# A transformer block on one core: loads, squares, splits, staging and transposes put at other places at four hand-overs

## The edit

It acts at four places. At the start the gain of mem is loaded from ScalarE's queue in four quarters, a mem quarter is asked for ahead of each of the first four weight pieces and an x quarter behind each of the next four; the evacuations of the mem quarters, the squares of mem and x and the mean squares of mem stand later in their engines' lists, and the last mem gain earlier. At the gates, the splits of the gate columns stand behind the last rotations, the exponential of lambda ahead of the Gelu, and GpSimd's staging waits for the compressed keys and not for the block sums. At the branches all eight sets of transposes and their evacuations, the second branch's first, stand ahead of the first product. At w_out pieces 4 to 6 of the first tile are asked for behind h and the gain gx instead of ahead of them.

```diff
@@ -399,8 +399,6 @@
 
                 cols = slice(q * NW, (q + 1) * NW)
                 sp.dma_start(mn[:, :, cols], mem_v[:, :, cols]).then_inc(mem_landed[q], 16)
-                if q:
-                    sp.dma_start(gmem[:, cols], norm_mem_g[0][cols].partition_broadcast(P)).then_inc(gmem_landed[q], 16)
 
             def x_quarter(q):
 
@@ -416,14 +414,11 @@
             kv, wi = pieces_of(w_xkv[0]), pieces_of(w_in[0])
             for t in range(2):
                 for n in range(PIECES):
-                    if t == 0 and n in (0, 2, 4):
-                        for q in {0: (0,), 2: (1,), 4: (2, 3)}[n]:
-                            mem_quarter(q)
+                    if t == 0 and n < 4:
+                        mem_quarter(n)
                     load(n, T_KV + t, kv[n][:, :, t * NW:(t + 1) * NW])
-                    if t == 0 and n >= 6:
-                        x_quarter(n - 6)
-                    if t == 1 and n < 2:
-                        x_quarter(n + 2)
+                    if t == 0 and n >= 4:
+                        x_quarter(n - 4)
             with sp.Fori(0, T_CMP + 1 - T_QKV) as i:
                 for n in range(PIECES):
                     load(n, i + T_QKV, wi[n][:, :, bass.ds(i * NW, NW)])
@@ -445,13 +440,14 @@
                 for n in range(PIECES):
                     load(n, i + T_BR, br[n // 4][n % 4][:, :, bass.ds(i * NW, NW)])
             wo = pieces_of(w_out[0])
-            for n in range(PIECES - 1):
+            for n in range(WR):
                 load(n, T_WO, wo[n][:, :, 0:NW])
 
             sp.wait_ge(w_used, T_WO * PIECES + WR)
             sp.dma_start(h[:, :, :], x_v).then_inc(h_landed, 16)
             sp.dma_start(gx, norm_x_g[0].partition_broadcast(P)).then_inc(gx_landed, 16)
-            load(PIECES - 1, T_WO, wo[PIECES - 1][:, :, 0:NW])
+            for n in range(WR, PIECES):
+                load(n, T_WO, wo[n][:, :, 0:NW])
             with sp.Fori(1, N_WO) as i:
                 for n in range(PIECES):
                     load(n, i + T_WO, wo[n][:, :, bass.ds(i * NW, NW)])
@@ -566,7 +562,7 @@
             last.then_inc(cmp_staged, 1)
 
             pool.wait_ge(rope_done, 2)
-            pool.wait_ge(blk_ready, 2)
+            pool.wait_ge(cmp_done, 1)
             with pool.Fori(0, N_G) as g:
                 for j in range(2):
                     pool.wait_ge(dT_ready, g * 2 + j)
@@ -948,16 +944,16 @@
                     PV(5)
 
 
-            def output_transposes(q):
-
-                first = (ZQ, NQ)[q // 2]
-                if q == 0:
+            pe.wait_ge(ev_done, 48 + 1)
+            pe.wait_ge(sc_free, 48 + LAG)
+            for n in range(4):
+                c, hf = n // 2, n % 2
+                transposes(G_OT + n, [(z[:, c, NQ + (4 * hf + t) * P:NQ + (4 * hf + t + 1) * P], t * P) for t in range(4)])
+            for n in range(4):
+                c, hf = n // 2, n % 2
+                if n == 0:
                     pe.wait_ge(subln_done, C * DA_H)
-                    pe.wait_ge(sc_free, 48 + LAG)
-                elif q == 2:
-                    pe.wait_ge(ev_done, 48 + 1)
-                for c in range(C):
-                    transposes(G_OT + 2 * q + c, [(z[:, c, first + (4 * (q % 2) + t) * P:first + (4 * (q % 2) + t + 1) * P], t * P) for t in range(4)])
+                transposes(G_OT + 4 + n, [(z[:, c, ZQ + (4 * hf + t) * P:ZQ + (4 * hf + t + 1) * P], t * P) for t in range(4)])
 
             def branch_part(i, n):
                 if n < 4:
@@ -984,13 +980,10 @@
                     last.then_inc(tp_ready[c], 1)
 
 
-            output_transposes(0)
             for n in range(PIECES):
-                if n % 2 == 0:
-                    quarter_evacuated(G_OT, n // 2)
+                if n in (0, 2):
+                    evacuated(G_OT + 6 + n // 2)
                 branch_part(0, n)
-                if n < 3:
-                    output_transposes(n + 1)
             with pe.Fori(1, N_BR) as i:
                 for n in range(PIECES):
                     if n == MIX_AFTER:
@@ -1317,7 +1310,9 @@
 
                 return cols if n + AHEAD < PIECES else following
 
-            nc.scalar.dma_start(gmem[:, 0:NW], norm_mem_g[0][0:NW].partition_broadcast(P)).then_inc(gmem_landed[0], 16)
+            for q in range(4):
+                cols = slice(q * NW, (q + 1) * NW)
+                nc.scalar.dma_start(gmem[:, cols], norm_mem_g[0][cols].partition_broadcast(P)).then_inc(gmem_landed[q], 16)
             act.wait_ge(consts_ready, 1)
             A(warm[:, :], ident[:, 0:1], ACT.Square)
 
@@ -1358,10 +1353,10 @@
             quarter_hi(G_MEM, 1, orr)
             for k in range(PIECES):
                 hi(k, T_KV)
-                if k in (0, 2):
+                if k in (1, 3):
                     quarter_hi(G_MEM, 2 + k // 2, orr)
-                if k in (3, 4):
-                    squares(k - 3, ssq[:, k - 3:k - 2], mn[:, k - 3, :], square_a)
+                if k in (5, 6):
+                    squares(k - 5, ssq[:, k - 5:k - 4], mn[:, k - 5, :], square_a)
             for c in range(C):
                 copy_acc(c, T_KV, T_KV, stage_a[:, c, :], 0)
             for c in range(C):
@@ -1374,10 +1369,8 @@
                         evac(G_MK + c, kxT[:, :, c * P:(c + 1) * P], four(G_MK + c))
                 if 2 <= k < 6:
                     quarter_hi(G_X, k - 2, xr)
-                if k in (3, 4):
-                    for q in range(4):
-                        act.wait_ge(x_landed[q], 16)
-                    squares(2 + k - 3, ssq[:, 2 + k - 3:3 + k - 3], xn[:, k - 3, :], square_a)
+                if k in (6, 7):
+                    squares(2 + k - 6, ssq[:, 2 + k - 6:3 + k - 6], xn[:, k - 6, :], square_a)
             for c in range(C):
                 copy_acc(c, T_KV + 1, T_KV + 1, vmem[:, c, :], 0)
             act.wait_ge(angle_ready, 1)
@@ -1408,6 +1401,8 @@
             act.sem_inc(acc_free[1], 1)
             act.wait_ge(acc_free[0], T_NG + 2)
             act.sem_inc(act_steps, 1)
+            act.wait_ge(lam_in, 1)
+            A(lamb[:, 2:4], lamb[:, 0:2], ACT.Exp).then_inc(lam_exp, 1)
             for t in range(2):
                 act.wait_ge(hid_ready, t + 1)
                 A(hid[:, t, :], B[5 + t][:, 0:60], ACT.Gelu).then_inc(hid_done, 1)
@@ -1418,8 +1413,6 @@
             act.wait_ge(cmp_ready, 1)
             A(kcT[:, :], B[7][0:64, 0:60], ACT.Copy).then_inc(cmp_done, 1)
             A(vc[:, :], B[7][0:N_CMP, 64:320], ACT.Copy).then_inc(cmp_done, 1)
-            act.wait_ge(lam_in, 1)
-            A(lamb[:, 2:4], lamb[:, 0:2], ACT.Exp).then_inc(lam_exp, 1)
 
             def exps(U, u, nk, x=0):
 
@@ -1488,14 +1481,16 @@
                         acc_wait(c, step + T_BG, step + T_BG)
                         A(gates[:, c, bass.ds(g * 1024 + 512 * j, NW)], B[c], ACT.Tanh, scale=rhalf[:, c:c + 1]).then_inc(acc_free[c], 1)
 
+            for n in range(8):
+                c, hf, first = (n % 4) // 2, n % 2, 8 if n < 4 else 0
+                evac_hi(G_OT + n, H_OT + n, orr[:, 0, first + 4 * hf:first + 4 * hf + 4, c * P:(c + 1) * P])
+
             def mix_hi(i):
                 for c in range(C):
                     act.wait_ge(tp_ready[c], i + (G_MIX // 2 + 1))
                     A(xr[:, 0, bass.ds(i * 4, 4), c * P:(c + 1) * P], four(c), ACT.Copy).then_inc(hi_done, 1)
 
             for n in range(PIECES):
-                if n < 4:
-                    quarter_hi(G_OT, n, orr)
                 hi(n, T_BR)
             with act.Fori(1, N_BR) as i:
                 for n in range(PIECES):
@@ -1769,20 +1764,18 @@
             quarter_lo(G_MEM, H_MEM, orr, 0)
             mem_gain(1)
             lo(-2, 0)
+            quarter_lo(G_MEM, H_MEM, orr, 1)
             lo(-1, 0)
-            quarter_lo(G_MEM, H_MEM, orr, 1)
             mem_gain(2)
+            mem_gain(3)
             for n in range(PIECES):
                 lo(n, T_KV)
-                if n in (0, 2):
+                if n in (1, 3):
                     quarter_lo(G_MEM, H_MEM, orr, 2 + n // 2)
-                if n == 0:
-                    mem_gain(3)
-                if n == 5:
-                    for c in range(C):
-                        mean_square(0, c, 1 + c)
                 if n == 7:
                     x_gain(0)
+            for c in range(C):
+                mean_square(0, c, 1 + c)
 
             dve.wait_ge(tp_ready[0], G_POS // 2 + 1)
             V.tensor_copy(posT[:, :], B[2][:, 0:CMP_LEN]).then_inc(tp_free[0], 1)
@@ -1857,8 +1850,6 @@
                                     last = V.tensor_tensor(blk[rows, t, 8 * lh:8 * lh + 8, :, :], seen,
                                                            place.unsqueeze(2).unsqueeze(3).broadcast_to([64, 8, N_G, N_CMP]), ALU.add)
                             last.then_inc(blk_ready, 1)
-                    for n in range(PIECES - AHEAD):
-                        lo(n, T_NG, NG_COLS)
                 done = tiles
                 for c in range(C):
```

(12 more changed lines are left out.)

## What the kernel has to compute

```python
xn = rms_norm(h, norm_mix_g)
z = xn @ w_in                        # split into zq, zk, zv, nq, nkv, ng, bg
o_da  = diff_attention(rope(zq), rope(zk), zv, lam, ...)      # 8 heads, causal
o_nsa = nsa_attention(nq, nkv, sigmoid(ng), compress(...))    # 16 heads in 4 groups
gates = sigmoid(bg)
mix = gates[0] * (o_da @ w_branch_da) + gates[1] * (o_nsa @ w_branch_nsa)
h = h + mix @ w_out
h = h + memory_cross_attention(rms_norm(h, norm_x_g), rms_norm(mem, norm_mem_g), w_xq, w_xkv, w_xo)
h = h + peer_ffn(rms_norm(h, norm_ffn_g), ...)                # top-16 of 16384 experts, 8 heads
return rms_norm(h, norm_final_g)
# 256 rows of x, 256 rows of mem, D = 2048, float32
```

## Baseline

| | |
|---|---|
| median of 3 runs | 2207.52 us (2207.04 to 2208.18) |
| the profiled execution | 2207.04 us, span 2204.5 us |
| TensorE matmul, busy | 1886.1 us (86%), 6587 instructions |
| VectorE, busy | 1295.3 us (59%) |
| ScalarE, busy | 585.2 us (27%) |
| GpSimd, busy | 723.8 us (33%) |
| DMA, mean of the span | 318 GB/s |
| chain that ended last | PE 47%, DMA 40%, DVE 6%, issue 5% |

### Profiler output for the unedited kernel

How to read it: one execution, slowest core, us unless ns; L and a number is a source line. 1 busy time by engine, 2 the same in 40 slices (tenths; PEclk the granted TensorE clock), 3 DMA queues, 4 the chain that set the end, 5 groups by cost and what they waited for, 6 DMA issues and landing times.

```text
span 2204.5 us, 22288 instructions
## 1 busy us (share of the span) xinstructions
PE 1886.1 (86%) x6587; PEld 1114.2 (51%) x6587; DVE 1295.3 (59%) x2172; ACT 585.2 (27%) x1057; POOL 723.8 (33%) x621
## 2 busy tenths in 40 slices
PE   8999999999999999989987777777777777777776
PEld 7888787777778886634432222222222222222222
DVE  6554557777766554787255565566466466556444
ACT  5544445555544442211111111111111111111101
POOL 1000001010000000545465455455555455455542
PEclk9999999999999999999999999999999999999999
DMA  8666743444346665999999999999999999999998
GB/s 294 186 180 205 220 140 111 118 114 114 115 156 191 232 214 179 396 402 398 414 415 422 421 422 422 422 422 422 422 422 422 422 422 421 422 422 421 422 421 330
DMA packets 160384, 700.84 MB, mean 318 GB/s; under 512 B 15520, under 2 KB 19648, under 8 KB 94032
## 3 DMA queue, kind: packets, MB, share of 16 engines
q0 software_dynamic: 74144, 537.32, 59.0%
q1 hardware_dynamic: 86048, 162.68, 23.6%
q10 hardware_dynamic: 144, 0.26, 0.0%
HBM read 698.11 MB, written 2.10 MB: 318 GB/s over the span
## 4 chain that ended last, share of the span: by engine, by line
PE 47%; DMA 40%; DVE 6%; issue 5%; POOL 2%; ACT 1%; SPq 1%; POOLq 0%; DVEq 0%; ACTq 0%
DMA v_ring<-in_peer_v_dram,idx_v 31%; PE banks L1198 10%; PE banks L741 9%; PE banks L743 9%; PE banks L742 9%; DMA big<-in_peer_u_dram,idx_u 7%; DVE product L2217 2%; PE banks L859 2%; PE banks L1091 1%; PE banks L721 1%; PE banks L1167 1%; PE banks L843 1%; DMA wraw<-in_w_xkv_dram 1%; PE banks L850 1%; POOL v_ring L608 1%
## 5 line engine op out<-in xcount | busy, mean ns | idle before, releaser
L1198 PE MATMUL banks<-v_ring,kxT 128*128 128x512 f32 x1920 | 886.5, 606 | 281.5 <-DMA v_ring<-in_peer_v_dram,idx_v 269.1
L2217 DVE SCALAR_TENSOR_TENSOR product<-big,xn 128x2048 f32<-128x2048 f32 x256 | 586.8, 2292 | 408.9 <-DMA big<-in_peer_u_dram,idx_u 402.0
L1198 PEld LDWEIGHTS banks<-v_ring,kxT 128*128 128x128 f32 x1920 | 348.4, 190 | 817.8 <-ACT kxT L1647 393.6
L599 POOL DMA_INDIRECT big<-in_peer_u_dram,idx_u x256 | 362.6, 1416 | 218.8 <-DVE product L2217 120.0
L608 POOL DMA_INDIRECT v_ring<-in_peer_v_dram,idx_v x240 | 287.0, 1196 | 397.1 <-PE banks L1198 353.3
L1741 DVE TENSOR_TENSOR ws<-wraw,ws 128x1024 fp32r<-128x1024 f32 (+1 forms) x248 | 295.5, 1195 | 194.5 <-ACT ws L1314 192.5
L1647 ACT ACTIVATE kxT<-ident,ga 128x128 f32<-128x128 f32 x240 | 95.7, 401 | 976.4 <-PE banks L1198 969.3
L1314 ACT ACTIVATE ws<-wraw 128x1024 fp32r<-128x1024 f32 (+1 forms) x248 | 255.1, 1033 | 233.9 <-PE banks L743 200.2
L741 PE MATMUL banks<-ws,xr 128*128 128x512 f32 x736 | 294.4, 400 | 3.1 <-ACT big L1346 2.2
L743 PE MATMUL banks<-ws,xr 128*128 128x512 f32 x736 | 287.2, 390 | 0.0
L742 PE MATMUL banks<-ws,xr 128*128 128x512 f32 x736 | 286.7, 389 | 0.0
(11 more groups left out here) (295 smaller groups left out, 1500.4 us busy)
## 6 DMA issues: line engine op xcount, KB each, us to landing
wraw<-in_w_in_dram SPq DMA_DIRECT2D x152, 512.0 KB, 3.6
wraw<-in_w_out_dram SPq DMA_DIRECT2D x32, 512.0 KB, 4.1
wq<-in_peer_wq_dram SPq DMA_DIRECT2D x21, 512.0 KB, 17.1
wraw<-in_w_xkv_dram SPq DMA_DIRECT2D x16, 512.0 KB, 7.0
wraw<-in_w_branch_da_dram SPq DMA_DIRECT2D x16, 512.0 KB, 3.7
wraw<-in_w_branch_nsa_dram SPq DMA_DIRECT2D x16, 512.0 KB, 3.7
wraw<-in_w_xq_dram SPq DMA_DIRECT2D x8, 512.0 KB, 3.7
wb<-in_peer_wq_dram SPq DMA_DIRECT2D x8, 512.0 KB, 7.5
```

What stands on the lines that cost most here:

```text
L599: nc.gpsimd.indirect_dma_start(u_ring[:, r, :], None, peer_u[0], bass.IndirectOffsetOnAxis(ap=idx_u[par][:, j:j + 1], axis=0)).then_inc(u_ ...
L1198: last = nc.tensor.matmul(V_BANKS[c][n], diag[:, r, :], v_ring[:, r, n * NW:(n + 1) * NW], start=(first and j == 0), stop=(final and j == ...
L2217: V.scalar_tensor_tensor(out=product, in0=u_ring[:, r, :], scalar=1.0, in1=xn3[:, par, :], op0=ALU.mult, op1=ALU.mult, accum_out=dots[:, p ...
```

## A guess before measuring

TensorE was taken as the limit until about 880 us, then the chain through routing and expert rows. Start 5, gates 7, branches 3 and output weights 2 summed to 17 us: 2224 us, 8 in 10 between 2215 and 2232.

## On the chip

New time over old: 1.013, so slower.

The changed kernel takes 2234.72 us (median of 4 runs, 2232.55 to 2236.94) and the kernel before 2207.28 us beside it: 27.4 us more, a ratio of 1.013 with a 95% interval of 1.0117 to 1.0141. The profiled execution took 2235.71 us at a span of 2234.0 us.

What follows compares the result with a forecast made beforehand.

Steps and rivals of the forecast that it cites:

- the clock only among what could make the kernel faster: Branches: unbroken branch products running at full clock, one of three conditions for ending on the other side, 2205 us; faster 0.02.
- Start, forecast 5 us: First tile to second: accumulator leaves 4 us late, plus about 0.5 for mem quarters and second-tile squares; taken as 5 us.
- the mean squares would stand in front of the first accumulator: Start: split, gain, mean squares and first power precede the accumulator: 4 us late, 2 more if a square is in front.
- The new order of the loads and the late squares of x: Start: mem quarters in front of each weight piece and the squares in the second tile add about 0.5 us.
- Gates, forecast 7 us: Gates and compression: 6 us for splits behind the rotations and late staging, and 1 for table loads.
- The wait behind the rotations: Gates: gate splits wait for four rotations, 24 operations of 0.18 us, holding TensorE about 2.7 us.
- The staging: Gates: GpSimd's staging follows the compressed keys; nearly all its 4.7 us precedes the first scores, about 3.6 net.
- The table load ahead of the Gelu: Gates: table loads of the moved exponential add 1 us.
- Branches, forecast 3 us: Branches: three more pairs of about 2 us precede the first product, three 0.8 us gaps go, start 1.9 later: about 3.
- Output weights, forecast 2 us: w_out: piece 4 lands near 724 us, is split by 726.5, and TensorE wants it at 724.3: 2 us.
- nothing behind would give the loss back: Behind about 880 us: routing and expert rows start later by what is lost before; nothing after gives it back.
- the waits did not hide behind one another: Opposite case, all places: waits hiding behind one another, one of three conditions for ending at 2205 us; faster 0.02.

## Afterwards

### Why the prediction was wrong

The prediction was 2224 us with a range up to 2232; the kernel takes 2234.7. The direction and the places were right, the sum of 17 us was 10 too small.

The step that failed is the price of a wait. The sum added up how long TensorE would be held at each hand-over, and had no term for what the matmuls behind the wait lose; the forecast named the clock only among what could make the kernel faster.

The main cause of the measured 27.4 us is that TensorE, the limit up to about 880 us, was made to wait at four hand-overs, and that its granted clock fell to 1.2 GHz behind these waits (0.50 of full speed from 640 to 645 us, between the branch transposes), so that the work after each was slower too. With small matmuls put into the waits and no wait taken away, the kernel takes 10.2 us less, 17.2 over the kernel before. (The filled kernel also spares a stretch of half clock that the kernel before has, 1.6 us of matmul time, and by the times as they stand it is 6.9 us less, so that the split is not exact.) The profiles give the same picture by another way: of 29.5 us more span, 15.5 are idle time of TensorE and 14.0 are busy time of the same matmuls. So the clock is about 10 us by the one way and up to 14 by the other, and the waits are about the forecast 17 or a little less. That their sum came so near is in part luck, as the start had more idle time than forecast (6.9 us, forecast 5) and the gates and branches less (5.4 and 1.0, forecast 7 and 3). The trace before had shown the price of a wait: behind its 3.16 us wait at 615 us the first 12 branch matmuls took 4.4 us and the next 12 took 2.8, at a granted clock of 0.87 over that stretch. The row with the wait was used in the forecast, the slow matmuls behind it were not. The Trainium skill, TensorE: Matmul & The Clock Gate, Part 1: The HAM clock gate, says that the slow level is the default and that activity releases the fast one; by that rule, the trace agrees: full clock from 634 to 651 us once the gaps were filled, 0.60 without.

Point by point:

- Start, forecast 5 us, measured 11.0 by the starts of w_in and 12.0 by putting the start back. The step that the mean squares would stand in front of the first accumulator was right in kind and size: TensorE waited 5.3 us there, where it had waited 1.4, 3.9 more for a forecast of 4. What was mis-sized is the rest. The new order of the loads and the late squares of x were taken as 0.5 us together: the first delayed the first tile by 3.2 us (with a granted clock of 0.81 from 15 to 24 us in it), the second opened a wait of 1.5 a tile later. The half clock behind the wait for the accumulator, not in the sum, added 2.2. The delay of the first tile counts because the late squares stood behind it: with the squares and mean squares put back alone the kernel takes 8.3 us less, w_in starts 9.9 us earlier, and the load order that stays costs 1.0 us in that trace.
- Gates, forecast 7 us, measured 9.0 by the starts and 6.9 by putting them back. The wait behind the rotations was as forecast (2.6, forecast 2.7). The staging was forecast at 3.6 us from its length in the kernel before, 4.7 us; alone it takes 1.9 us, and TensorE's wait for it grew by 0.8 us only (0.96 to 1.72). The table load ahead of the Gelu cost 2.07 us where the copies ahead of it were late, forecast 1, and nothing in two other runs. The half clock took 1.9 us of the first piece in the loop.
- Branches, forecast 3 us, measured 5.2. The count of pairs in a row was right; a pair was taken as 2 us and takes 2.6 (640.58 to 643.16), because its transposes run at the half clock, 1.99 us where 1.27 are enough between small matmuls. Of the loss 1.0 us is idle time and 4.3 are slower matmuls.
- Output weights, forecast 2 us, measured 4.1: the wait was 2.27 us, as forecast, and the other 1.8 are slower matmuls behind it, at a granted clock of 0.94 over the stretch from 743 to 771 us.
- That nothing behind would give the loss back was right: from 29.0 us at the second tile of w_out to 29.5 at the end. The start, the gates, and the branches with the output weights, each put back without the others, gave 12.0, 6.9 and 11.4 us, 30.3 in all for a whole of 27.4, so that the waits did not hide behind one another.

What stays open: the split of the last 11.4 us between branches and w_out was read from the trace and not run; nor was the order of the loads put back alone. The share of the clock is known from one kernel with filled waits and from busy times, as 10 to 14 us and not closer.

### What to carry to other kernels

Where TensorE is the limit, price a new wait at its length and again at what the matmuls behind it may lose: here about 16 us of waits carried 10 to 14 us of slower work. Look in the trace before for waits and read the matmuls right behind them. An operation that hides beneath a busy engine can be slower there than by itself, so its length in its old place need not be what it costs in the new one: here 4.7 us beneath VectorE's work became 1.9. And what a late item in an engine's list costs depends on what is late in front of it: the same delayed first tile cost about 1 us at the start of w_in with the squares early, and fell on top of a 5.3 us wait with the squares late.

### What the runs showed of the hardware

- Granted clock: with waits of 0.6 us between pairs of transposes the clock stayed at the lower level (0.60 over 634 to 651 us), and with six small matmuls ahead of the first pair and three after each pair it was full in the same stretch.
- A wait of 2.1 us at 18 to 20 us in the kernel before was followed by a pair of transposes and 12 matmuls at 0.39 to 0.47 us, and one of 2.61 us ahead of 327 us in the changed kernel by a granted clock of 1.00 up to 335 us; one of 2.51 us at 18 us in the changed kernel was followed by matmuls of 0.63. So waits of nearly equal length had different prices, and the cost of one wait behind its end was between 0 and 2.2 us here.
- GpSimd's copies of 128x256 took 1.17 and 1.39 us while VectorE split weights from two inputs in SBUF, and 0.40 us while VectorE was idle; the last pair of copies, with VectorE idle in both kernels, took 0.74 and 0.75 together. The Trainium skill, SBUF — State Buffer, Who interferes with whom, says that a VectorE instruction with two SBUF inputs contends with a GpSimd instruction that reads SBUF; by that rule, the trace agrees with these numbers.
- A matmul on two float32 operands of 128x128 is listed as two instructions, and in a row each matmul takes 0.23 us (40 in 9.10 us).
